# Memory keys and values in overlapping blocks, the key transposes of the projection moved ahead of a product, the first mixing tile joined ahead of the weight splits, and the router computed in four column groups

**Trace summary.** How to read it: one execution, slowest core, us unless ns; L and a number is a source line. 1 busy time by engine, 2 the same in 40 slices (tenths; PEclk the granted TensorE clock), 3 DMA queues, 4 the chain that set the end, 5 groups by cost and what they waited for, 6 DMA issues and landing times. The chain is left out here.

```text
span 3509.6 us, 56486 instructions
## 1 busy us (share of the span) xinstructions
PE 3293.9 (94%) x21902; PEld 2990.7 (85%) x21902; DVE 1660.1 (47%) x3601; ACT 1417.9 (40%) x2992; POOL 532.6 (15%) x478
## 2 busy tenths in 40 slices
PE   4999999998999996999659999999999999999997
PEld 2888888886777775888449999999999999999997
DVE  3544554553667775555463333333333333333454
ACT  4333333332788883333123333333333333333443
POOL 0111111111411112222010011110011111011232
PEclk8999999999999998999769999999999999999999
DMA  5111111112754444555324555554455554455685
GB/s 201 38 57 53 47 49 56 50 46 78 228 165 117 125 114 145 182 182 181 108 91 128 157 160 157 157 157 128 149 157 157 157 157 136 142 166 157 203 276 199
DMA packets 336509, 474.66 MB, mean 135 GB/s; under 512 B 22832, under 2 KB 250032, under 8 KB 336176
## 3 DMA queue, kind: packets, MB, share of 16 engines
q1 hardware_dynamic: 317728, 403.79, 35.9%
q0 software_dynamic: 18576, 68.03, 7.0%
HBM read 360.33 MB, written 111.41 MB: 134 GB/s over the span
## 5 line engine op out<-in xcount | busy, mean ns | idle before, releaser
L1894 DVE TENSOR_TENSOR warm_lo<-warm_stage,warm_hi 128x2048 fp32r<-128x2048 f32 x192 | 440.0, 2292 | 624.5 <-ACT warm_hi L1400 623.5
L1400 ACT ACTIVATE warm_hi<-warm_stage 128x2048 fp32r<-128x2048 f32 x192 | 366.6, 1909 | 3.7 <-DMA warm_stage<-in_w_gate 2.6
L2000 PE MATMUL exp_ps_g<-exp_xT_hi,warm_lo 128*128 128x384 f32 x1024 | 345.9, 338 | 1.7 <-DVE exp_xT_lo L1901 1.7
L2000 PE MATMUL exp_ps_u<-exp_xT_hi,warm_lo 128*128 128x384 f32 x1024 | 345.9, 338 | 0.0
L2000 PE MATMUL exp_ps_u<-exp_xT_lo,warm_hi 128*128 128x384 f32 x1024 | 345.9, 338 | 0.0
L2000 PE MATMUL exp_ps_g<-exp_xT_lo,warm_hi 128*128 128x384 f32 x1024 | 345.9, 338 | 0.0
L2000 PE MATMUL exp_ps_u<-exp_xT_hi,warm_hi 128*128 128x384 f32 x1024 | 345.9, 338 | 0.0
L2000 PE MATMUL exp_ps_g<-exp_xT_hi,warm_hi 128*128 128x384 f32 x1024 | 345.9, 338 | 0.0
L936 ACT ACTIVATE att_prob<-att_prob,att_o 128x256 f32<-128x256 f32 (+1 forms) x576 | 265.8, 464 | 76.2 <-DVE att_o L980 73.2
L1778 POOL DMA_INDIRECT scratch_y<-exp_ye,route_slots x45 | 98.5, 2189 | 1188.9 <-ACT exp_ye L1868 1179.5
L1852 ACT ACTIVATE exp_hT_hi<-exp_hid 128x768 fp32r<-128x768 f32 x64 | 54.2, 847 | 427.5 <-DVE exp_hid L1915 427.5
(11 more groups left out here) (300 smaller groups left out, 7846.4 us busy)
## 6 DMA issues: line engine op xcount, KB each, us to landing
warm_stage<-in_w_gate SPq DMA_DIRECT2D x128, 512.0 KB, 4.5
warm_stage<-in_w_up SPq DMA_DIRECT2D x128, 512.0 KB, 4.5
warm_stage<-in_w_down SPq DMA_DIRECT2D x128, 512.0 KB, 4.5
mix_o<-scratch_o SPq DMA_DIRECT2D x72, 264.0 KB, 3.0
att_v<-scratch_v SPq DMA_DIRECT2D x64, 256.0 KB, 3.9
scratch_xn<-mix_xn SPq DMA_DIRECT2D x24, 520.0 KB, 3.2
prj_x<-in_x SPq DMA_DIRECT2D x24, 512.0 KB, 3.4
att_v<-scratch_v SPq DMA_DIRECT2D x192, 64.0 KB, 2.1
```

What stands on the lines that cost most here:

```text
L1400: self.nc.scalar.activation(self.hi[:, m % self.RW, :, :], self.stage[:, m % self.RS, :, :], ACT.Copy).then_inc(self.hi_sb, 1)
L1894: nc.vector.tensor_tensor(w_lo[:, m % RW, :, :], stage[:, m % RS, :, :], w_hi[:, m % RW, :, :].bitcast(F32), ALU.subtract).then_inc(s["w_l ...
L2000: x_ = nc.tensor.matmul(ps[:, f, 0:S], a[:, m % RW, k, f * P:(f + 1) * P], b[:, k, :], start=(n == 0), stop=(n == 3 * KC - 1))
```

**Old kernel.**

| | us |
|---|---|
| median of 3 runs | 3509.1 (3502.82 to 3510.45) |
| profiled execution, its own time | 3511.3 |
| its span in the trace | 3509.6 |
| memory phase and start of the projection, up to its first product | 82.4 |
| mixing phase, from its first issue to its first product | 26.0 (1327.9 to 1353.9) |

**Reference program.**

```python
h = rmsnorm(x, g_mix); z = h @ w_in                  # 1024 -> 2304: q_a, k_a, v_a, uv_b, q_c
o_a = dilated_attention(rope(q_a), rope(k_a), v_a)   # 8 heads, 3 patterns, merged by softmax of their lse
o_b = spatial_gating(gelu(uv_b))                     # layernorm, then a 128x128 product per group
kv = rmsnorm(mem, g_mem) @ w_mem_kv                  # keys and values of the memory
o_c = softmax(q_c @ k_mem * scale) @ v_mem           # 4 heads over 256 memory rows
x = x + concat(rmsnorm(o_a), rmsnorm(o_b), rmsnorm(o_c)) * g_out @ w_out
xn = rmsnorm(x, g_ffn)
aff = softmax(xn @ w_router)                         # 16 experts, then top-k per expert
x = x + expert_choice(xn, aff); out = rmsnorm(x, g_final)
```

**Patch.** Four parts, in three phases.

1. **Memory phase.** The rows are loaded in four blocks into two buffers. TensorE turns the raw rows, and the norm is applied when keys and values are copied out (`scale=rstd`). Transposes and PSUM have two buffers each, and blocks 0 and 1 are turned ahead of the first product. `w_in` comes in 24 pieces of 768 columns through five slots. Tile 0 of the projection is loaded, squared and scaled here, and tile 1 loaded (class `Tokens` holds identity, `x` and the cos/sin table through both phases). The padding stores move to the projection phase, where they write from `obc`, set to zero by POOL; ScalarE waits for them before it first writes `obc`.
2. **Projection phase.** `turn_k` and `out_k` stand ahead of the uv product and its square. The layer norm is two instructions with three operands each and stands behind the maxima. Waits for constants move to where these are used.
3. **Mixing phase, start.** Tile 0's outputs are loaded first; its join stands ahead of or among the splits of `w_out`, and the first product waits for the row blocks one by one.
4. **Router.** `w_r`, padded to 32 columns, is loaded as weights and `xnT` moves, 128 columns; the row blocks go to four column groups, so that a bank holds four partial sums. ScalarE copies them (`parts`), and one more product with four identities on top of each other (`fold`, made by POOL) adds them up and turns them back.

The core of the diff. TensorE and ScalarE in `memory_phase`:

```diff
+                pe.wait_ge(id_loaded, 16)
+                turn(0)
+                turn(1)
+                for n in range(NM):
+                    product(n)
+                    if n + 2 < NM:
+                        turn(n + 2)
+                    if n:
+                        turn_k(n - 1)
+                turn_k(NM - 1)
...
+                for n in range(NM - 1):
+                    for q in range(n * PER, (n + 1) * PER):
+                        hi(q)
+                    out_kv(n)
+                act.wait_ge(tok.x_loaded[0], 32)
+                act.wait_ge(squared, NM)
+                nc.scalar.activation(junk[:], x[:, 0, :], ACT.Square, accum_out=ssx).then_inc(tok.s["squared_x"], 1)
+                for q in range(PIECES - PER, PIECES):
+                    hi(q)
+                act.wait_ge(tok.s["powered_x"], 1)
+                nc.scalar.activation(x[:, 0, :], x[:, 0, :], ACT.Copy, scale=rsx).then_inc(tok.s["scaled_x"], 1)
+                out_kv(NM - 1)
```

TensorE in `project_phase`:

```diff
                         product(ps_a, u, 3 * D_A + 2 * D_B, D_C).then_inc(s["z_qc"], 1)
+                        if not is_first(t):
+                            turn_k(t - 1)
                         ge(pe, s["v_sb"], t)
                         product(ps_b, u, 3 * D_A, 2 * D_B).then_inc(s["z_uv"], 1)
-                        if not is_first(t):
-                            turn_k(t - 1)
```

VectorE at the start of `mix_phase`, and TensorE's router there (`gather(t - 2)` stands between `turn(t + 1, 1 - u)` and `product(t, u, 1)`):

```diff
                 join(0, 0, 1)
+                lo_w(0, 1)
                 mean_a(0)
+                lo_w(2, 3)
                 lo(0, 0)
+                lo_w(4, 5, 6, 7)
                 join(1, 1, 1)
...
+                    for n in range(KC // lanes):
+                        for g in range(lanes):
+                            k = n * lanes + g
+                            x_ = nc.tensor.matmul(ps_g[g * LANE:(g + 1) * LANE, 0:P], w_r[:, k, :], xnT[:, k, :], start=(n == 0),
+                                                  stop=(n == KC // lanes - 1))
+                    x_.then_inc(s["parts_ps"], 1)
+
+                def gather(t):
+                    pe.wait_ge(s["fold_set"], 1)
+                    pe.wait_ge(s["parts_sb"], t + 1)
                     ge(pe, s["rexp_sb"], t)
-                    for k in range(KC):
-                        x_ = nc.tensor.matmul(ps_r[:, 0:NE], xnT[:, k, :], w_r[:, k, :], start=(k == 0), stop=(k == KC - 1))
-                    x_.then_inc(s["r_ps"], 1)
+                    nc.tensor.matmul(ps_r[:, 0:NE], parts[:], fold[:], start=True, stop=True).then_inc(s["r_ps"], 1)
```

More of the change, by code:

```diff
@@ L201, in _, with out_m, lo @@
             def _(dve):
-                nc.vector.memset(zero[:], 0.0).then_inc(zeroed, 1)
-                dve.wait_ge(loaded, 64)
+                def out_m(n):
+                    dve.wait_ge(turned, n + 1)
+                    ge(dve, kv_ps, n - 1)
+                    nc.vector.tensor_copy(mT[n % 2], psT[:, n % 2, :, :]).then_inc(turned_sb, 1)
+                def lo(q):
+                    k, cols = piece(q)
+                    dve.wait_ge(hi_done, q + 1)
+                    nc.vector.scalar_tensor_tensor(out=w_lo[:, k, cols], in0=stage[:, q % RI, :], scalar=g_mix[:, k:k + 1],
+                                                   in1=w_hi[:, k, cols].bitcast(F32), op0=ALU.mult, op1=ALU.subtract).then_inc(lo_done, 1)
@@ new lines, in _ @@
+                for n in range(NM - 1):
+                    for q in range(n * PER, (n + 1) * PER):
+                        lo(q)
+                    if n + 2 < NM:
+                        out_m(n + 2)
+                    if n:
+                        out_kT(n - 1)
+                dve.wait_ge(tok.s["squared_x"], 1)
+                nc.vector.tensor_scalar(msx, ssx, 1.0 / D, EPS, ALU.mult, ALU.add).then_inc(tok.s["meaned_x"], 1)
+                for q in range(PIECES - PER, PIECES):
+                    lo(q)
@@ L222, in _, with turn @@
+                out_kT(NM - 2)
+                out_kT(NM - 1)
             @block.tensor
             def _(pe):
-                pe.wait_ge(w_scaled, KC)
-                for n in range(NM):
-                    pe.wait_ge(scaled, n + 1)
+                def turn(n):
+                    pe.wait_ge(m_loaded[n], 16)
+                    ge(pe, turned_sb, n - 1)
                     for k in range(KC):
-                        last = nc.tensor.transpose(psT[:, k, :], m[:, n, k * P:(k + 1) * P], ident[:])
+                        last = nc.tensor.transpose(psT[:, n % 2, k, :], m[:, n % 2, k * P:(k + 1) * P], ident[:])
@@ L229, in _, with product @@
                     last.then_inc(turned, 1)
+                def product(n):
                     pe.wait_ge(turned_sb, n + 1)
-                    if n:
-                        pe.wait_ge(k_sb, n)
-                        pe.wait_ge(v_sb, n)
+                    ge(pe, k_sb, n - 1)
+                    ge(pe, v_sb, n - 1)
                     for k in range(KC):
-                        last = nc.tensor.matmul(psKV[:], mT[:, k, :], w[:, k, :], start=(k == 0), stop=(k == KC - 1))
+                        if n == 0:
+                            pe.wait_ge(w_scaled, k + 1)
+                        last = nc.tensor.matmul(psKV[:, n % 2, :], mT[n % 2][:, k, :], w[:, k, :], start=(k == 0), stop=(k == KC - 1))
@@ L1358, in body @@
                             turn(t + 1, 1 - u)
+                        if not first:
+                            gather(t - 2)
                         product(t, u, 1)
@@ L1366, in _ @@
                 turn_n(NT - 1, 1)
+                gather(NT - 2)
                 route(NT - 1)
+                gather(NT - 1)
 class Weights:
```

300 lines of the change are left out of this document (169 added, 131 removed).

**Predicted.** TensorE was taken to bound the steady stages, while openings wait on hand-overs between engines and DMA. Terms 31 + 12.5 + 0 + 12 = 55.5 us off 3509.1 gave 3454 us, range 3437 to 3476.

**Effect.** The kernel now needs 1.6% less time.

Before 3508.2 us (4 runs), after 3449.9 us (3447.4 to 3454.5, 4 runs): ratio 0.9837 [0.9820, 0.9854]. A second set of five runs gave 3450.2, ratio 0.9842 [0.9828, 0.9855]. The forecast of 3454 was near, but several of its terms were not.

| us | to first projection product | projection | attention | mixing | choice and experts |
|---|---|---|---|---|---|
| before | 82.37 | 783.85 | 461.67 | 393.78 | 1787.93 |
| after | 61.10 | 766.15 | 456.05 | 376.52 | 1787.48 |
| gained | 21.3 | 17.7 | 5.6 | 17.3 | 0.4 |
| forecast | A 31 | B 12.5 | none | C + D 12 | none |

A forecast was written before the change was run, and what follows sets the result against it.

The forecast's parts named there:

- A: Memory and first projection tile: overlapped blocks bring the first projection product some 30 us earlier; 31 us, from 23 to 33.
- B: Projection order: key transposes ahead of the uv product remove TensorE's wait for the key copy; 12.5 us, from 9 to 15.
- C: First mixing tile: first product 7 us earlier, but TensorE then idles ahead of tile 1; 0, from 3 gained to 3 lost.
- D: Router in quarters: 1.2 us with the sum instead of 1.70, 0.5 a tile, 24 tiles; 12 us, from 5 to 19.
- begin the splits near 18: Memory stage: ScalarE can begin splitting input weight pieces near 18 us instead of 23.57.
- the five-deep ring holds 2.0 MB against 1.8 before, so DMA latency is covered as before: Memory stage: DMA latency of weight pieces stays hidden, so the TensorE and VectorE queues both end near 48 us.
- my 1 us: First projection products: TensorE stays at full clock, worth 1 to 2 us, taken as 1.
- late memory stage: Rival: memory stage ends at 58, VectorE copies waiting for splits and TensorE for copies; A 21, total 3464; chance 0.13.
- I cost it at nothing: Projection: layer norm in two instructions behind the maxima is hidden by TensorE's product; at most 0.9 us a tile otherwise.
- I take the middle, 0.9: Router: the sixteen instructions take 0.9 us, between 1.18 at the attention value product's price and 0.59 if halved again.
- all four groups at the same time: Rival: router's four column groups run fully in parallel, 0.83 us with the sum; 21 us gained, total 3445; chance 0.12.
- The slower case: Rival: mixing-tile sum waits for ScalarE's copy, TensorE's clock falls, 5.5 us lost a tile; total 3586; chance 0.03.

The follow-up runs named there:

- m_ring: The changed kernel with six places instead of five in the ring of input weight pieces: 3443.1 us (1 run), first projection product at 56.95 us.
- m_start: The changed kernel with memory block 1 and the first two input weight pieces loaded early and split between the squares: 3446.5 us (1 run).
- c_warm: The changed kernel with 36 idle identity transposes on TensorE between the first mixing product and tile 1's transposes: 3447.1 us (1 run).
- best: The changed kernel with the old mixing start, six ring places, early first loads and idle transposes at early TensorE waits: 3431.5 us (5 runs), ratio to before 0.9792.

**Why the prediction was right, and where it was not.**

That the sum came out is in good part luck: A was put 10 us too high and C 3, B and D 11 to 13 too low, and in the profiled pair attention, at which I had put nothing, added 5.6 that I take for scatter. (The 3439 of the combined bounds takes all four at their best, not two or three.) Step by step:

- **A, forecast 31, measured 21.3; outside its own 23 to 33.** The TensorE queue was right to 0.1 us. The step that failed is the pair "begin the splits near 18" and "the five-deep ring holds 2.0 MB against 1.8 before, so DMA latency is covered as before". The splits began at 21.69, because the last block was issued at 15.4, where I had 13, and landed at 19.06; a piece took 1.31 instead of VectorE's 0.95, because five places with 4.6 us to land, 0.94 on ScalarE and 1.02 on VectorE turn over in 6.56 us, 1.31 a place (m_ring's expectation has 1.28). The time to land was not covered: a sixth place took 4.1 us off. So the last copy ended at 55.9, not 48, and m_start and m_ring show the two halves. Between the same ends the overlap of the blocks gave 8.8 us (64.7 to 55.9) instead of 16.7, and the way from the last copy to tile 0's transposes, with stores and loading moved, 12.4 (13.4 to 0.9), as I had it; no run parts these edits from one another. The other 1.9 of the miss is the clock, which I took to stay: 0.9 in tile 0's transposes (1.94, not 1.04) and the 1 us for the first products. The Trainium skill, "TensorE: Matmul & The Clock Gate", section "The HAM clock gate", which I had set against my 1 us, is borne out here: granted 0.50 from 62 to 64. The waits of 1.3 us at 34 to 64, from which I argued, are no measure for one of 7.92. By my own sign, a first product beyond 60 us, A was wrong (61.10; 59.90 in the second set). The late memory stage among my rivals names the time that A came to, with another cause: TensorE waited for ring and ScalarE, not for VectorE's copies.
- **B, forecast 12.5, measured 17.7.** Right mechanism, two mis-sized terms. Two transposes and the first product take 0.45, not 0.6, and the one more change costs nothing that shows. And layer norm, "I cost it at nothing", is most of it: with the kernel before standing for both undone, key order alone gives 783.85 - 780.00 = 3.9 us, layer norm alone 783.85 - 782.76 = 1.1, both 17.7. In the kernel before the exponentials end 0.23 us ahead of the transposes that need them (timeline of before):

```profile
237.07 0.21 ACT L419 ACTIVATION_READ_ACCUMULATOR prj_prob<-prj_ps_s,prj_stat 128x1 f32 x1
...
237.51 1.04 PE L626 MATMUL prj_ps_x<-prj_ident,prj_prob 128*128 128x128 f32 x8
```

  Of the 0.76 us a tile that both edits save, the key order alone could keep these 0.23, or 5.3 us in 23 tiles (3.9 measured); the rest came back as the wait for the exponentials. I asked what hides layer norm, and not what comes next when the first wait goes.
- **C, forecast 0 (-3 to 3), measured a loss of 2.8 to 3.6.** That is by the start of tile 2's transposes, 49.2 to 50.1 us into the stage against 46.5 before. The picture was right: first product earlier, tile 1 late, clock down. Two sizes failed, because VectorE's splits and GpSimd's work slow one another. The first product came 4.2 us earlier, not 7: the sums and the power took 2.17 + 2.12 + 1.52 = 5.81 us instead of 3.07. And "tile 1 comes some 2 us earlier" became 0.5 later than before (34.9 against 34.4): the splits took 1.2 more, and VectorE waited 3.15 us for tile 0's split, not 2. The clock was 1.8 to 2.4 of the loss.
- **D, forecast 12 (5 to 19), measured 18 to 20.** The mis-sized term is "I take the middle, 0.9" for the sixteen: 0.57, and 0.66 with the 0.08 ahead of them. The sum, put at 0.3, costs 0.14 us (1610.97 to the next product at 1611.11) and the 0.10 ahead of it. The rival of all four groups at the same time came true, 0.83 us a tile against its 0.87; the Trainium skill, "TensorEngine Tiling (Array Packing)", section "Overview", allows up to 4 times, the runs give 3.3. Rows 8 were the wrong neighbour, as I read it now: two groups, and the ends weigh on eight instructions only; no run was made for them.
- **The slower case** did not come: in the steady tiles the sum never waits (only behind the last two tiles, 0.9 us together).

**What to carry to other kernels.**

When one wait is removed, look for the operand that arrives next after it and how much it has in hand; here two edits that are each worth 1 to 4 us are worth 18 together, so undo each alone, and both, before crediting either. A ring's pace is the time to land plus all its users' times, over its places; compare that with the busiest user before taking a stage as compute-bound. Reordering work on a busy engine leaves its sum, and may put it beside a neighbour that slows it.

**What the runs showed of the hardware.**

VectorE operations with two SBUF inputs and GpSimd operations that read SBUF took turns. A 128x256 VectorE operation with two SBUF inputs took 1.39 us beside GpSimd's sum and 0.43 alone, and ended just behind that sum; splits and sums in the mixing stage took 3.49 for two and 2.17 for one, instead of 2.42 and 1.26. One by one they ended in turn, 1.1 us apart: split 1293.98, sum 1295.11, split 1296.19, sum 1297.31. A reduction from PSUM beside the same sum kept its 1.22. The Trainium skill, "SBUF — State Buffer", section "SBUF: two separate sides", says that the two engines share one port pair by an exclusive lock, held for the whole instruction, for VectorE operations with two SBUF inputs against GpSimd operations that read SBUF, and the traces agree.

The four quarters of TensorE gave 3.3 of 4, and a product over 32 rows between products over 128 cost more than one over 128: 0.32 us to the next product (1456.81 to 1457.13) against 0.14, and 1.02 instead of 0.93 from the transposes ahead to it.

Idle transposes of the identity, 0.11 us each at full rate, held the granted clock at 1.00 beside waits that the kernel keeps (c_warm, best); they paid 1.8 to 2.4 us at one place and 0.7 at another, where a wait of 2.37 us follows. What makes attention scatter by 8 us stays open: no run here was made for it.
